# Feature-major tokens, a third key in flight, key rotations finished on GpSimd

## The edit

The tokens are loaded feature-major (`x_feat`), and the transposes are gone. ScalarE squares eight feature tiles, VectorE adds them up, TensorE takes the column means of 128 tokens at a time, ScalarE and VectorE form the inverse roots, and a matmul of `ones` with diagonal matrices spreads them over the partitions. VectorE multiplies each feature tile by that row. Three keys are accumulated tile by tile, the third one tile behind. The split weights have three buffers and are still filled two keys ahead. The last addition of a key's rotation moves from VectorE to GpSimd, which also sums the squares of the core's own tokens. The first 16 modulation products read the condition from PSUM. The two context spreads move behind the `swish` jobs. The diff's core:

```diff
+    _scores = [("score", 3 * _h - 3 + _g) for _g in range(3)]
     if _h == 0:
-        JOBS += [("key", 0), ("key", 1), ("ctx_row", 0), ("ctx_row", 1)]
+        JOBS += [("key", 0), ("key", 1)]
+    elif _h == 1:
+        JOBS += [("key", 2), ("key", 3)] + _scores + _two_ada()
     else:
-        JOBS += [("key", 2 * _h)] + (_two_ada() if _h > 1 else []) + [("score", 3 * _h - 3 + _g) for _g in range(3)]
-        JOBS += [("key", 2 * _h + 1)] + _two_ada()
+        JOBS += [("key", 2 * _h)] + _two_ada() + _scores + [("key", 2 * _h + 1)] + _two_ada()
...
-NRAW, NSPLIT = 8, 2
+NRAW, NSPLIT, LOOK = 8, 3, 2
...
+        if _job == ("key", 2):
+            BANK[_job] = 4
+            _single = 2
+        else:
+            BANK[_job] = 2 * (_pair % 2)
+            _pair += 1
...
+            def token_means():
+
+                pe.wait_ge(sq_act, KT - 2)
+                keep_awake(AWAKE_MEAN)
+                for half in range(2):
+                    pe.wait_ge(acc_ok, half + 1)
+                    for t in range(4 * half, 4 * half + 4):
+                        last = mm(ps[:, MEAN_BANK, t:t + 1], acc[:, t * P:(t + 1) * P], mean_d[:, 0:1], True, True)
+                last.then_inc(mean_ok, 1)
+
+            def token_rows():
+
+                keep_awake(AWAKE_ROOT)
+                for half, ready in enumerate((diag_act, diag_pool)):
+                    pe.wait_ge(ready, 4)
+                    for t in range(4 * half, 4 * half + 4):
+                        last = mm(ps[:, ROW_BANK + half, t % 4 * P:(t % 4 + 1) * P], ones[:, :], diag[:, t, :], True, True)
+                    last.then_inc(row_ok, 1)
+                keep_awake(AWAKE_KEY)
...
                     key_step(1, k - 1)
+                    if k > 1:
+                        key_step(2, k - 2)
...
+                order = [(k, half, pair) for half in range(2) for pair in (h_h, l_h, h_l)]
+                if i == 0 and k == 0:
+                    order = [(0, 0, h_h), (0, 1, h_h)] + [(0, half, pair) for half in range(2) for pair in (l_h, h_l)]
+                elif i == 1 and k == 0:
+                    order = [(0, half, pair) for half in range(2) for pair in (h_h, h_l)]
+                elif i == 1 and k == 1:
+                    order = [(0, half, l_h) for half in range(2)] + order
...
             def key(i):
+                if i == 2:
+                    return
                 for k in range(KT - 1 if i < 2 else 0, KT):
                     last = key_step(i, k)
                 last.then_inc(full[BANK["key", i]], 1)
+                if i == 1:
+                    for k in range(KT - 2, KT):
+                        last = key_step(2, k)
+                    last.then_inc(full[BANK["key", 2]], 1)
...
+            act.wait_ge(cs_ok, 1)
+            copy(cond_ps, c_row[:, :]).then_inc(cs_ps_ok, 1)
...
+                if k >= 2:
+                    act.wait_ge(acc_step, max(1, k - 2))
+                for tok in ((slice(0, LAT),) if k < KT - 1 else (slice(0, HALF_TOK), slice(HALF_TOK, LAT))):
+                    act.activation(sq[:, k % 2, tok], x_feat[:, k, tok], ACT.Square).then_inc(sq_act, 1)
+            act.wait_ge(mean_ok, 1)
+            act.activation(ssq[:, :], ps[:, MEAN_BANK, 0:NS], ACT.Sqrt, bias=eps[:, :]).then_inc(root_ok, 1)
+            act.wait_ge(rst_ok, 1)
+            for t in range(4):
+                copy(diag[:, t, :], ident[:, :], scale=rst[:, t:t + 1]).then_inc(diag_act, 1)
...
-                s = SPLIT_NO[job] + NSPLIT
-                if s < len(SPLITS):
+                s = SPLIT_NO[job] + LOOK
+                if NSPLIT <= s < len(SPLITS):
...
+                act.wait_ge(xn_ok, n + 1 if k == 0 else k + 2)
                 if n >= 2:
                     act.wait_ge(h_lo_ok, n - 1)
-                b = BANK[job]
                 act.wait_ge(mod_ok, k + 1)
-                act.activation(hf[:, n % 2, :], ps[:, b, :], ACT.Identity, bias=sh1[:, k:k + 1], scale=hscale[:, k:k + 1]).then_inc(free[b], 1)
-                act.wait_ge(*freed(job))
-                copy(h_hi[:, k, half * HALF_TOK:(half + 1) * HALF_TOK], hf[:, n % 2, :]).then_inc(h_hi_ok, 1)
-                if n == 1:
-                    split_hi(SPLITS[1])
+                act.activation(hf[:, n % 2, :], x_feat[:, k, tok], ACT.Identity, bias=sh1[:, k:k + 1], scale=hscale[:, k:k + 1]).then_inc(hf_ok, 1)
+                act.wait_ge(hf_ok, n + 1)
+                copy(h_hi[:, k, tok], hf[:, n % 2, :]).then_inc(h_hi_ok, 1)
+                if n < 2:
+                    copy(rst_row[:, tok], ps[:, ROW_BANK + n, :]).then_inc(row_sb_ok, 1)
+                if n in (1, 3):
+                    act.wait_ge(w_hi_ok, 1)
+                    split_hi(SPLITS[(n + 1) // 2])
...
+            pool.wait_ge(const_ok, 6)
+            pool.wait_ge(rst_ok, 1)
+            for t in range(4, NS):
+                pool.tensor_scalar(diag[:, t, :], ident[:, :], rst[:, t:t + 1], None, ALU.mult).then_inc(diag_pool, 1)
+
             pool.wait_ge(w_lo_ok, 1)
             split_lo(SPLITS[1])
+            split_lo(SPLITS[2])
+            pool.wait_ge(own_sq_ok, 1)
+            for n in (4, 2):
+                then(pool.tensor_tensor(hO[:, 0:n, :], hO[:, 0:n, :], hO[:, n:2 * n, :], ALU.add))
+            pool.tensor_tensor(hO[:, 0, :], hO[:, 0, :], hO[:, 1, :], ALU.add).then_inc(own_sum_ok, 1)
...
+            def key(i):
+                pool.wait_ge(*freed(("key", i)))
+                pool.tensor_tensor(K[i % 4][:, :], K[i % 4][:, :], t2[i % 2][:, :], ALU.add).then_inc(k_rot, 1)
+
+            parts = {("key", 0): key, ("key", 1): lambda i: split_next(("key", i)), ("score", 1): score_sum, ("norm", 0): norm}
...
+                dve.scalar_tensor_tensor(out=w, in0=w, scalar=1.0, in1=cond_ps if tile < 2 * KT else c_row[:, :], op0=ALU.mult, op1=ALU.mult,
...
+            def scale_tokens(k):
+
+                dve.wait_ge(row_sb_ok, 2)
+                dve.tensor_tensor(x_feat[:, k, :], x_feat[:, k, :], rst_row, ALU.mult).then_inc(xn_ok, 1)
+
             def ada_sum(n):
 
+                if n < KT:
+                    scale_tokens(n)
...
+            for k in range(1, KT - 1):
+                dve.wait_ge(sq_act, k + 1)
+                if k > 1:
+                    dve.wait_ge(acc_step, k - 1)
+                dve.tensor_tensor(acc, sq[:, 0, :] if k == 1 else acc, sq[:, k % 2, :], ALU.add).then_inc(acc_step, 1)
+            dve.wait_ge(acc_step, KT - 2)
+            for half in range(2):
+                tok = slice(half * HALF_TOK, (half + 1) * HALF_TOK)
+                dve.wait_ge(sq_act, KT + half)
+                dve.tensor_tensor(acc[:, tok], acc[:, tok], sq[:, (KT - 1) % 2, tok], ALU.add).then_inc(acc_ok, 1)
+
+            def first_tokens(half):
+                tok = slice(half * HALF_TOK, (half + 1) * HALF_TOK)
+                dve.wait_ge(row_ok, half + 1)
+                dve.tensor_tensor(x_feat[:, 0, tok], x_feat[:, 0, tok], ps[:, ROW_BANK + half, :], ALU.mult).then_inc(xn_ok, 1)
+
+            dve.wait_ge(cs_ps_ok, 1)
             ada_tile(0)
+            dve.wait_ge(root_ok, 1)
+            dve.reciprocal(rst[:, :], ssq[:, :]).then_inc(rst_ok, 1)
             ada_tile(1)
+            first_tokens(0)
+            dve.wait_ge(*chunk_in(CHUNK_OF[SPLITS[0]]))
+            dve.tensor_copy(W_hi[0][:, :, :], W[CHUNK_OF[SPLITS[0]] % NRAW][:, :, :]).then_inc(w_hi_ok, 1)
+            first_tokens(1)
...
-                rotate(lambda rows: src[rows], cos, lambda rows: sin[rows], grid(dst[:, :]), lambda rows: grid(t2[:, :])[rows], b)
-                dve.wait_ge(*freed(job))
-                dve.tensor_tensor(dst[:, :], dst[:, :], t2[:, :], ALU.add).then_inc(k_rot, 1)
-                dve.wait_ge(k_rot, i + 1)
+                if i >= 2:
+                    dve.wait_ge(k_rot, i - 1)
+                rotate(lambda rows: src[rows], cos, lambda rows: sin[rows], grid(dst[:, :]), lambda rows: grid(t2[i % 2][:, :])[rows], b)
```

More of the change, by code:

```diff
@@ L123 @@
     JOBS += [("glu_gate", _k), ("glu", _k)]
-JOBS += [("swish", _k) for _k in range(KT)]
+JOBS += [("swish", _k) for _k in range(KT)] + [("ctx_row", 0), ("ctx_row", 1)]
 JOBS += [("decay_sum", 0)]
@@ L178 @@
         _add_chunks(_job, [("ada", 2 * _i), ("ada", 2 * _i + 1)])
[L179 to L180 removed]
+        if _i < 2:
+            _held = (SPLITS[:2], SPLITS[2:NSPLIT])[_i]
     elif _job in SPLIT_NO:
[L182 removed]
+        _next = SPLIT_NO[_job] + LOOK
+        _held = SPLITS[_next:_next + 1] if _next >= NSPLIT else []
     elif _job == ("down", 0):
@@ L185 @@
 N_CHUNK = len(CHUNKS)
-TOKEN_GROUPS = (range(4), range(4, 6), range(6, 8), (8, 9))
-SPARE_BANK, AWAKE_FIRST, AWAKE_LAST = 3, 24, 4
+MEAN_BANK, SPARE_BANK, ROW_BANK, COND_BANK = 2, 3, 4, 6
+AWAKE_MEAN, AWAKE_ROOT, AWAKE_KEY = 20, 8, 14
 OUT_PARTS = (slice(0, 4), slice(4, 6), slice(6, 8))
@@ L194 @@
 PAIRS = ("key", "mix_tok", "decay_sum", "cached", "norm")
-NO_BANK = ("retain", "ada", "cada")
+NO_BANK = ("retain", "ada", "cada", "turn")
```

(102 more changed lines are left out.)

78 lines of the change are left out of this document (37 added, 41 removed).

## What the kernel has to compute

```python
h = rms_norm(x, n1_pre) * (1 + sc1) + sh1      # x: (tokens, 1024 features)
proj = h @ w_in
q, k, v, g_ret, u_a, u_b, gate_ret, gate_conv = jnp.split(proj, cuts, axis=-1)
q = axial_rope(q, rows)
k = axial_rope(k, rows)
# rms_norm: x * rsqrt(mean(x * x, over features) + EPS) * w
# sh1, sc1: silu(cond) @ ada_w + ada_b
```

## The kernel as it stood

| | before |
|---|---|
| time, median of two runs | 544.89 us (544.89 to 544.9) |
| time of the profiled execution | 543.4 us |
| span of its slowest core (core 5) | 541.6 us (cores 539.1 to 541.6) |
| PE busy | 512.2 us, 95% |
| DVE busy | 368.1 us, 68% |
| ACT busy | 185.7 us, 34% |
| POOL busy | 59.2 us, 11% |
| mean granted TensorE clock, by core | 0.986 to 0.996 |

### Its profile

The page is one execution under the profiler, slowest core; times in us unless marked ns, Lnnn a source line. Parts: engine busy times, 40 slices in busy tenths (PEclk is TensorE's granted clock), DMA queues, the critical chain, the costliest instruction groups (busy, mean ns, idle before and its releaser), DMA issues.

```text
span 541.6 us, 8988 instructions; the slowest of 8 cores (539.1 to 541.6 us)
## 1 busy us (share of the span) xinstructions
PE 512.2 (95%) x3516; PEld 485.8 (90%) x3516; DVE 368.1 (68%) x814; ACT 185.7 (34%) x373; POOL 59.2 (11%) x57
## 2 busy tenths in 40 slices
PE   2779999999999999999999999899999999999994
PEld 0757788888899999999999999899989999999993
DVE  2798889898986799998879666256366665441003
ACT  6679740100102422522121375233724233332010
POOL 0020036244162000000000000000060000000000
PEclk9989899999999999999999999999999999999997
DMA  8999963767768667478549989999948999998831
GB/s 245 326 336 330 302 204 91 221 200 224 232 197 235 195 209 229 146 208 256 159 138 291 297 267 263 285 337 329 291 134 261 334 341 336 323 325 256 268 122 45
DMA packets 37423, 132.58 MB, mean 245 GB/s; under 512 B 4047, under 2 KB 5583, under 8 KB 37253
## 3 DMA queue, kind: packets, MB, share of 16 engines
q1 hardware_dynamic: 36069, 131.13, 77.2%
q10 hardware_dynamic: 1312, 0.88, 0.6%
HBM read 131.12 MB, written 0.87 MB: 244 GB/s over the span
## 4 chain that ended last, share of the span: by engine, by line
PE 87%; ACT 5%; DVE 3%; DMA 2%; issue 1%; POOL 1%; ACTq 0%; POOLq 0%
PE ps L456 86%; DMA W<-chunks 2%; ACT ps L749 1%; PE ps L512 1%; DVE x_all L1180 1%; POOL W_lo L1056 1%; ACT hf L845 1%; ACT h_ctx L805 1%; DVE W L1143 0%; DVE y L1501 0%; DVE y L1500 0%; DMA c_in<-cond 0%; ACT x_own L749 0%; ACT h_hi L723 0%; ACT L902 0%
## 5 line engine op out<-in xcount | busy, mean ns | idle before, releaser
L456 PE MATMUL ps<-hO,W 128*128 128x150 f32 (+1 forms) x768 | 108.9, 302 | 0.5 <-ACT sig_r L902 0.5
L456 PEld LDWEIGHTS ps<-hO,W 128*128 128x128 f32 x768 | 107.5, 191 | 1.8 <-issue 0.8
L456 PE MATMUL ps<-m,W 128*128 128x150 f32 x832 | 107.6, 290 | 0.6 <-DVE cv L1535 0.6
L456 PEld LDWEIGHTS ps<-m,W 128*128 128x128 f32 x832 | 106.8, 189 | 1.5 <-DVE cv L1535 0.8
L1330 DVE SCALAR_TENSOR_TENSOR conv_y<-u,vec,conv_y 128x150 f32<-128x150 f32 x240 | 70.3, 368 | 0.0
L1143 DVE SCALAR_TENSOR_TENSOR W<-W,c_row 128x1024 f32<-128x1024 f32 x48 | 61.5, 1320 | 0.1
L456 PE MATMUL ps<-h_hi,W_hi 128*128 128x512 f32 x128 | 51.9, 405 | 1.6 <-ACT h_hi L723 1.5
L456 PE MATMUL ps<-h_hi,W_lo 128*128 128x512 f32 x128 | 50.3, 394 | 2.0 <-POOL W_lo L1056 1.9
L456 PE MATMUL ps<-h_lo,W_hi 128*128 128x512 f32 x128 | 50.6, 395 | 0.4 <-DVE h_lo L1202 0.4
L456 PE MATMUL ps<-g,W 128*128 128x148 f32 x352 | 44.5, 289 | 0.0
L456 PEld LDWEIGHTS ps<-g,W 128*128 128x128 f32 x352 | 44.4, 190 | 0.0
(11 more groups left out here) (222 smaller groups left out, 714.0 us busy)
## 6 DMA issues: line engine op xcount, KB each, us to landing
W<-chunks SPq DMA_DIRECT2D x233, 512.0 KB, 6.8
x_all<-x_seq SPq DMA_DIRECT2D x8, 512.0 KB, 9.5
tab<-tab SPq DMA_DIRECT2D x1, 1440.0 KB, 19.3
x_cols<-x_cols SPq DMA_DIRECT2D x1, 720.0 KB, 13.4
xO<-x_mid ACTq DMA_DIRECT2D x1, 600.0 KB, 14.9
x_own<-x_own SPq DMA_DIRECT2D x1, 512.0 KB, 11.0
x_ctx<-x_ctx SPq DMA_DIRECT2D x1, 512.0 KB, 5.4
tab<-tab SPq DMA_DIRECT2D x1, 381.0 KB, 14.2
```

Source lines behind the costliest of these rows:

```text
L456: mm = lambda out, l, r_, start, stop: pe.matmul(out, l, r_, start=start, stop=stop)
```

## Measured

The edit cost 5.9% of the run time.

The changed kernel takes 575.38 us (median of 11) against 544.43 us before (median of 10): 1.0589 times the time before, with a 95% interval of 1.0558 to 1.0621. Executions in which one die was plainly disturbed are left out of this ratio.

The account below looks back on a forecast made before the run. TensorE was taken as the bound from about 40 us, VectorE in the three-key stretch; 544.9 - 1 (earlier queries) + 4 (low-weight stall) = 548 us, set at 547 us for partial hiding, range 538 to 553 us.

Parts of the forecast that it names:

- a gain of 1 us: Up to the end of three keys and two queries: 78.2 us against 79.1 us before without the context spread.
- the sum: Whole kernel: 544.9 - 1 + 4 = 548 us, put at 547 us since longer lookahead and lighter VectorE may hide part.
- TensorE was fed nearly without gaps before, and the six groups of transposes that go away there are worth 5 us: From about 40 us on: only TensorE work removed and new stalls move the end; six groups of eight transposes, some 5 us.
- the forecast's 79.1 us: End of three keys and two queries in the kernel before, without the context spread; base for the forecast 78.2 us.
- VectorE becomes the pace at 4.8 us a feature tile: Three-key stretch: scaling brings VectorE from near 3.6 to 4.8 us a tile, against 4.1 us of TensorE work.
- The first key matmul at 28.3 us: Head of the kernel: eight serial accumulations and a diagonal matmul move the first key matmul from 27.66 to 28.3 us.
- the first stretch: The part up to the end of three keys and two queries, forecast to end at 78.2 us.
- The last low part of the tokens at 69 us: Key stretch: last low part at 69 us, GpSimd interference included, where two keys were wholly done at 61.99 us before.
- A wait of 4 us for key 3's low weights: After the first keys: key 3's low part stands on GpSimd behind key 1's addition, ready near 82.5 us; TensorE stalls some 4 us.
- A lighter VectorE later on: With the longer lookahead it may hide part of the 4 us stall: 547 us instead of 548 us.
- such a collision (3.15 us for an addition): Where VectorE and GpSimd collide, an addition on VectorE took 3.15 us; quoted beside the stall of some 4 us.

Follow-up runs that it names:

- the two variants with fillers and hole: The changed kernel with the last addition of each key rotation back on VectorE (ratio 1.0309); the changed kernel with scaling cut to 8 columns (ratio 1.0273).

## Looking back

### Why the prediction was wrong

The changed kernel takes 31 us more than the one before, where 2 us more were forecast. The main cause is VectorE. The change takes about 5 us of transposes off TensorE, but it puts eight additions of squares (8.6 us) ahead of the first key matmul and a scaling of 1.2 us into every feature tile, and VectorE then sets the pace of the keys. What it hands over to GpSimd, the last addition of each key's rotation, comes back to it as waits.

On core 6, whose clock stayed whole most of the time, 7.3 us are lost up to the end of three keys and two queries, where a gain of 1 us was forecast, and 11.3 us from there to the end of the last scores, where a wait of 4 us was forecast. The six cores whose clock was granted at 0.81 lost 12 us more, for which nothing was forecast. With the 42 filler matmuls ahead of the first key taken out, no core had a mean clock under 0.974, and the kernel took 565.5 us against 546 us: some 19 of the 31 us remain.

So three steps of the forecast failed: the first key matmul came 6 us later than the sum had it, the sum had no term for VectorE's operations that wait for GpSimd, and it had none for the clock.

That VectorE's added work is about half of the 19 us is shown by taking it away. With the scaling alone cut to 8 columns, executions with the clock whole took 560.3 and 562.0 us, against 565.5 us without the fillers, and the queries began 5 us sooner. With accumulation and scaling both nearly gone, and no fillers, core 6 ended 9.3 us sooner than with the change unaltered; this was on a chip that lowered the clock of every kernel. The other half is waits in the key stretch and the half clock behind them, read from the traces. With the additions also back on VectorE, core 6 ended another 3 us sooner, 6.6 us behind core 6 of the kernel before on that chip. How much of that comes from the new order of jobs (both keys ahead of the scores) and how much from the third key in flight was not tested.

- *TensorE was fed nearly without gaps before, and the six groups of transposes that go away there are worth 5 us.* They were removed, but the gain never showed. Even with VectorE's added work nearly taken out, three keys and two queries were done at 77.8 us on core 6, against 78.9 us before with the context spread taken out (the forecast's 79.1 us for core 5 is 79.0 by its own figures): the first key matmul still came 2.4 us later (30.1 us), and holes ahead of 40 us and before the last low part took the rest.
- *VectorE becomes the pace at 4.8 us a feature tile.* Right: 4.6 us by the timeline, 100% busy from 40 to 60 us. The forecast counted what this does to the tiles, but not to the operations around them.
- *The first key matmul at 28.3 us.* This term of the first stretch was mis-sized most: 34.3 us. The squares waited for the accumulation on VectorE, which ended at 23.4 us; the column means started only at 25.3 us, behind the fillers in TensorE's order, the roots came at 27.2 us, the four diagonals on GpSimd took 2.35 us, and a product, a copy and two spreads followed. Each step was short; I had counted their durations and not the turns between engines.
- *The last low part of the tokens at 69 us.* It ended at 76.0 us. Six of the 7 us are the later start. A low part that waited on GpSimd (2.83 us for 0.69) was allowed for; a wait of 2.0 us for ScalarE and two operations ahead of the last low part, a reciprocal of 180 columns (1.27 us) and a product of 1,440 columns (1.66 us, behind the low part in the kernel before), were not. From the first key matmul to the last low part it took 41.7 us where 40.7 us were forecast.
- *A wait of 4 us for key 3's low weights.* The mechanism was right: 2.2 us on core 6, 2.4 us on cores 0 to 5, and 3.8 us on core 7 and in most traces of the variants, behind two GpSimd additions.
- *A lighter VectorE later on.* The forecast let it hide part of the wait; the sign was wrong. GpSimd was busy for 88.8 us instead of 59.2, and VectorE's operations with both inputs in SBUF waited for it: a modulation product took 3.38 us instead of 1.2, four of them 7.8 us instead of 5.6, and the eight additions that finish the queries 9.3 us instead of 2.5. With the key additions back on VectorE those eight took 2.5 us again: of the 10.7 us that the move lifts off VectorE, 9.7 came back. The last table exponent came at 180.5 us instead of 166.8, the GLU gate behind it too, and TensorE stood for 4.5 us at 179 us, then ran at 0.54 of its clock from 185 to 190 us, so that the last scores took 7.3 us instead of 4.3. With the 2.2 us for the low weights that is 9.7 of the 11.3 us that core 6 loses between 86 and 191 us. The forecast quoted such a collision (3.15 us for an addition) but had no term for it. On core 7 the same stretch splits otherwise: 3.8 us for the low weights with a clock of 0.84 from 78 to 100 us, 2.5 us for weights from memory and 1.4 us for the gate.
- *The clock.* It was not in the sum at all. In all fourteen executions recorded of the changed kernel beside the one before, at least four cores had a mean of 0.94 or less, while the kernel before ran at 544.4 us.

How the two engines exclude each other is plain in one place: a low part that VectorE began at 36.08 us ended at 38.91 us, 0.55 us after GpSimd's low weights ended (38.36 us), and that is about what such a low part takes alone. The Trainium skill, page "SBUF — State Buffer", section "SBUF: two separate sides", states that VectorE's operations with two SBUF inputs and GpSimd's that read SBUF exclude each other for a whole instruction; this trace agrees.

What stays open is why the changed kernel drew the 0.81 grant so often. On the chip of the first variants a pair of cores with a mean of 0.944 or less came in none of 4 executions without fillers, in one of 4 with fillers and the hole behind them filled, in 6 of 10 of the two variants with fillers and hole, but in 3 of 7 of the kernel before too, and the unaltered change was not run there; on the second chip the clock was lowered with every kernel. So fillers with a hole behind them may invite it, but that is not shown.

### What to carry to other kernels

Before giving an engine a pass per tile, add up its passes for one tile and compare them with the engine that has to stay fed; removing 5 us from the fed engine is worth nothing if the feeder grows by 1.2 us a tile. Count a serial head in turns between engines, not in durations. Before moving an elementwise pass to GpSimd, look at what VectorE does beside it: operations with two inputs in SBUF queue behind it (a product took 3.38 us), while modulation products that read the condition from PSUM kept their 1.21 us beside GpSimd's low weights at 44.6 us; and low weights that GpSimd has to make next queue too.

### What the runs showed of the hardware

- The granted clock knew a third level beside 0.50 and 1.00: 0.81, held from about 57 to 215 us on cores 0 to 5, while cores 6 and 7 were mostly at 1.00 and never held it; in these executions it went by pairs of cores (4 and 5 apart from 6 and 7 on one die). The Trainium skill, page "TensorE: Matmul & The Clock Gate", section "Part 1: The HAM clock gate (the 'warmup' mystery)", states a peak-current limit of 13/16 for a whole die once three of its cores run dense matmuls. The level agrees (13/16 is 0.8125), the extent does not: here a pair of one die was spared, and the kernel before kept eight busy cores at 0.986 to 0.996 on one chip, and ran at 0.88 to 0.94 on another.
- Chips can differ more than kernels: the kernel before took 544.4 us, 546 us and 592.5 us at three times, the last on another chip than the second, and the change cost 5.9% where the clock was whole before and 11.3 us (1.9%) where it was cut throughout.
- A half clock (0.50 from 40 to 45 us) was free while TensorE waited for VectorE: filling the hole brought the clock to 1.00, and the time was 565.5 us, that of the kernel without fillers, whose key matmuls started 0.43 us apart until 51 us on core 4, instead of 0.23.
- A short operation can wait longer than it lasts: additions of 128x150 on VectorE, 0.32 us alone, took 1.16 us on the mean while GpSimd finished keys.
